# A decoder step over a paged cache: key pages loaded by SP, page by page, in place of POOL's indirect DMAs

## The chip, the cores and the metric

One Trainium2 chip, one core of it. The metric is the device time of one execution of the whole program in microseconds. Before the change the median of three runs is 803.05 us (800.71 to 804.64).

## The reference

One layer of a decoder trunk, for a prompt of 256 tokens and for 8 sample sequences of 8 new tokens each, with shared weights (model width 1024, 16 heads of 64).

- An adaLN conditioning vector of each sequence gives shift, scale and gate (w_ada, 1024 x 6144). A pre-RMSNorm and a modulation follow, then one input projection (w_in).
- Two groups of 8 heads: FoX, which is causal attention with a cumulative log-forget bias, and MoBA, which is block-sparse attention (three best past blocks of 256 by q . mean(k), and the own block) with a T5 bias.
- The prompt attends to itself. Each sample sequence attends to its new tokens and to 1024 cached ones that lie in 8 pages of 128 tokens: `cache_fox_k[page_table]`, and the same for the fox values, the moba keys and the moba values. The caches have 80 physical pages; `page_table` (8 x 8 integers) says which page of which sequence lies where. A page of one head group is 128 tokens x 512 floats, 256 KB. A sequence reads 8 pages x 4 caches, 8 MB.
- Group norms, the output projection w_out, then a mixture of 32 experts (top 1 group, top 2 experts in it), and a final norm.

All in float32. Outputs are the two y, and the new keys, values and log-forget rows.

## The kernel before, in words

The five engines run programs written out by hand, each in its own order; counting semaphores tie them together. A wait stops its engine and all that stands behind it there, SP's and POOL's DMA issues included.

A large SBUF tile, `ring`, has three slots of 32 KB a partition. Slot 0 holds in turn input weights, three parts of w_ada, then the cached keys of one sequence (fox in its first half, moba in its second), then w_out. Slots 1 and 2 end up holding the cached values of even and odd sequences. After the attention the whole ring is cut into four expert slots.

A half of slot 0 is laid out as partition p, quarter q, 2048 floats: partition 32a + l holds four consecutive tokens (4l to 4l + 3, 8 KB) of page 4q + a. The transfers before the change are indirect DMAs of POOL (`load_rows`, L497 to L503): one for each q, with one row number for each of the 128 partitions, from the table `v_row` that DVE works out of the page table (L941 to L944). So one such DMA moves 1 MB, 128 rows of 8 KB from four pages. `load_keys(p)` (L505) issues two for fox and two for moba keys of sequence p, `load_values(p)` (L513) four for its values. POOL's order is keys 0, values 0, values 1, a wait for the moba outputs of the prompt and a memset, keys 1, and then keys p and values p for p from 2 to 7 (L521 to L530).

What frees the buffers: keys of sequence 0 wait until the w_ada part in slot 0 has been used (`ring_free[0]` 4, by PE at L1383). The fox keys of sequence p wait for `kt_tp` 16(p - 1) + 8, that is until PE has turned the fox keys of p - 1, and the moba keys until it has turned the moba keys of p - 1. Values of p wait for `v_done` p - 1, the end of `pair_values(p - 2)`.

PE's loop over the sequences (L1652 to L1659): `pair_scores(p)` (L1599 to L1607) multiplies the queries with the turned keys; `turn_keys(p + 1)` (L1579 to L1591) waits for the key semaphores `k_in[g]`, then transposes 32 tiles of 128 x 128 a group into PSUM, eight banks, each of which ACT (fox, L702) or DVE (moba, L1098) copies out; `turn_pair(p)` transposes the probabilities; `pair_values(p)` (L1620 to L1637) multiplies them with the values. So keys of p + 1 are taken in while p's softmax runs, one sequence ahead.

SP issues the weights: w_ada and w_in up to the fourth w_ada load from the loop part (L395), which waits for `ring_free[1]`; then it sleeps until all keys are turned (`kt_tp` 128, L397), issues w_out, and the experts. Where the expert loop needs an address from a register, SP's DMA carries a register move (L421 to L424). A register load from SBUF (`value_load`) is used by POOL at L544, once for each expert.

Narrow transfers elsewhere in the program: at L537 POOL scatters the 320 token rows of 4 KB, twice over, by six indirect DMAs of 128, 128, 64, 128, 128 and 64 rows; at L564 it gathers such rows into SBUF by six of 128, 128, 128, 128, 64 and 64 rows; at L489 it loads a bias table with four direct DMAs, each into 32 partitions (0 to 31, 32 to 63, and so on) in rows of 1 KB, 256 KB each.

Of the kernel before, what the change touches and what calls it, by code (L numbers as in the profile page):

```python
# [31 lines left out]
NB = 8  # L32
# [8 lines left out]
PAGES = 8  # L41
# [82 lines left out]
def trunk_kernel(nc, ins, outs):  # L124
# [4 lines left out]
    n_phys = cache_fox_k.shape[1]  # L129
    cache_k, cache_v = [cache_fox_k, cache_moba_k], [cache_fox_v, cache_moba_v]  # L130
# [8 lines left out]
    with ExitStack() as ctx:  # L139
        def sb(name, shape, dt=F32):  # L140
            return ctx.enter_context(nc.sbuf_tensor(name, shape, dt))
# [10 lines left out]
        slot = [ring[:, i * SLOT:(i + 1) * SLOT] for i in range(RS)]  # L152
# [33 lines left out]
        table = tables[0:1, :]  # L186
        page_no = sb("page_no", [P, 1], I32)
        v_row = sb("v_row", [P, 2 * NB], I32)

        def region(a, n):  # L190
# [120 lines left out]
        k_in = [sem(f"k_in{g}") for g in range(2)]  # L311
        v_in = [sem(f"v_in{i}") for i in range(2)]
        ring_free = [sem(f"ring_free{i}") for i in range(RS)]
        exp_in = [sem(f"exp_in{i}") for i in range(ES)]
        exp_free = [sem(f"exp_free{i}") for i in range(ES)]
        table_in, cst_in, c_in, par_in, x_in, small_in = [sem(n) for n in (
            "table_in", "cst_in", "c_in", "par_in", "x_in", "small_in")]
# [12 lines left out]
        S = {n: sem(n) for n in names}  # L330
# [31 lines left out]
        @block.sync  # L362
        def _(sp):
            sp.dma_start(c_row[0:1, :], c_prompt).then_inc(c_in, 16)
            sp.dma_start(c_row[1:NSEQ, :], c_sample).then_inc(c_in, 16)
            sp.dma_start(cst[:], consts[:, 0:NCONST]).then_inc(cst_in, 16)
            ada = w_ada[0].rearrange("(k p) e -> p k e", p=P)
            win = w_in[0].rearrange("(k p) e -> p k e", p=P)

            def weights(i):  # L370
                return slot[i].rearrange("p (k e) -> p k e", k=KC)

            def load_ada(m):
                sp.dma_start(weights(ADA_SLOT[m]), ada[:, :, m * D:(m + 1) * D]).then_inc(ring_in[ADA_SLOT[m]], 16)

            sp.dma_start(weights(1)[:, 0:4], ada[:, 0:4, 0:D]).then_inc(ring_in[1], 16)
            sp.wait_ge(x_in, 32)
            sp.wait_ge(par_in, 16 * 5)
            sp.dma_start(weights(1)[:, 4:], ada[:, 4:, 0:D]).then_inc(ring_in[1], 16)
            sp.dma_start(weights(2)[:, 0:4], ada[:, 0:4, D:2 * D]).then_inc(S["ada_half"], 16)  # L380
            sp.dma_start(weights(2)[:, 4:], ada[:, 4:, D:2 * D]).then_inc(ring_in[2], 16)
            sp.dma_start(weights(0), win[:, :, 0:D]).then_inc(ring_in[0], 16)
            sp.wait_ge(ring_free[1], 1)
            sp.dma_start(weights(1)[:, :, 0:W], win[:, :, 1024:1536]).then_inc(ring_in[1], 16)
            sp.dma_start(weights(1)[:, :, W:], win[:, :, 1544:2056]).then_inc(ring_in[1], 16)
            sp.wait_ge(ring_free[2], 1)
            sp.dma_start(weights(2), win[:, :, 2056:3080]).then_inc(ring_in[2], 16)
            sp.wait_ge(ring_free[0], 1)
            load_ada(2)
            sp.wait_ge(ring_free[0], 2)  # L390
            load_ada(3)
            sp.wait_ge(ring_free[0], 3)
            load_ada(4)
            sp.wait_ge(ring_free[1], 2)
            load_ada(5)  # L395

            sp.wait_ge(S["kt_tp"], 16 * NB)  # L397
            sp.dma_start(slot[0].rearrange("p (k e) -> p k e", k=KC),
                         w_out[0].rearrange("(k p) e -> p k e", p=P)).then_inc(S["wo_in"], 16)

            def load_expert(e, k, inc):
                sp.dma_start(w1_of[k], w1[0, e].rearrange("(p k) n -> p k n", p=P)).then_inc(inc, 16)
                sp.dma_start(w3_of[k], w3[0, e].rearrange("(p k) n -> p k n", p=P)).then_inc(inc, 16)
                sp.dma_start(w2_of[k], w2[0, e].rearrange("(k p) n -> p k n", p=P)).then_inc(inc, 16)

            sp.wait_ge(S["v_done"], NB)
            load_expert(0, 0, exp_in[0])
            load_expert(1, 1, exp_in[1])
            sp.wait_ge(S["wo_read"], 1)
            load_expert(2, 2, exp_in[2])  # L410
            load_expert(3, 3, exp_in[3])

            sp.wait_ge(S["h_out"], 16 * 6)
            hv = scr_h.rearrange("(j p) d -> p j d", p=P)
            sp.dma_start(h_rows[:, 0:2], hv[:, 0:2]).then_inc(S["h_in0"], 16)
            sp.dma_start(h_rows[:, 2:], hv[:, 2:]).then_inc(S["h_in1"], 16)

            def expert_at(w, e, pat):
                return w[0, bass.ds(e, 1)].rearrange(pat, p=P)

            def load_expert_dyn(e, k, inc):  # L421
                sp.dma_start(w1_of[k], expert_at(w1, e, "o (p k) n -> p (o k) n")).then_inc(inc, 16)
                sp.dma_start(w3_of[k], expert_at(w3, e, "o (p k) n -> p (o k) n")).then_inc(inc, 16)
                sp.dma_start(w2_of[k], expert_at(w2, e, "o (k p) n -> p (o k) n")).then_inc(inc, 16)  # L424

            with sp.Fori(0, NE // ES - 1) as turn:
                for k in range(ES):
                    sp.wait_ge(exp_free[k], turn + 1)
                    load_expert_dyn(turn * ES + ES + k, k, exp_in[k])
            sp.wait_ge(S["tabs"], 1)  # L430
            nov = sp.value_load(nov_i[0:1, 0:1], min_val=0, max_val=MAXOV)
            with sp.If(nov > 0):
                with sp.Fori(0, nov) as i:
                    e = sp.value_load(ov_i[0:1, bass.ds(i + MAXOV, 1)], min_val=0, max_val=NE - 1)
                    sp.wait_ge(exp_free[0], i + NE // ES)
                    load_expert_dyn(e, 0, S["ov_in"])

            sp.wait_ge(S["out_fox"], 16 * 8)
            sp.wait_ge(S["out_moba"], 16 * 6)
            sp.wait_ge(S["fin_out"], 16 * 3)  # L440
# [3 lines left out]
        def _(pool):  # L444
# [49 lines left out]
            pool.wait_ge(S["f_ready"], 1)  # L494
            nc.gpsimd.memset(q_blk[:, 0], 0.0).then_inc(S["q_zero"], 1)

            def load_rows(cache, dst, p, inc):  # L497

                rows = cache[0].rearrange("r (l t) h d -> (r l) (t h d)", t=4)
                for q in range(2):  # L500
                    pool.indirect_dma_start(dst[:, 2048 * q:2048 * q + 2048], None, rows,  # L501
                                            bass.IndirectOffsetOnAxis(v_row[:, 2 * p + q:2 * p + q + 1], 0)
                                            ).then_inc(inc, 16)  # L503

            def load_keys(p):  # L505
                for g in range(2):
                    if p == 0:
                        pool.wait_ge(ring_free[0], 4)
                    else:
                        pool.wait_ge(S["kt_tp"], 16 * (p - 1) + 8 * (g + 1))  # L510
                    load_rows(cache_k[g], slot[0][:, 4096 * g:4096 * g + 4096], p, k_in[g])

            def load_values(p):  # L513
                if p < 2:
                    pool.wait_ge(ring_free[1 + p], 3 - p)
                else:
                    pool.wait_ge(S["v_done"], p - 1)
                for g in range(2):
                    load_rows(cache_v[g], slot[1 + p % 2][:, 4096 * g:4096 * g + 4096], p, v_in[p % 2])

            pool.wait_ge(S["v_row"], 4)  # L521
            load_keys(0)
            load_values(0)
            load_values(1)
            pool.wait_ge(S["out_moba"], 16 * 6)
            nc.gpsimd.memset(q_blk[:, 1], 0.0).then_inc(S["q_zero"], 1)
            load_keys(1)
            for p in range(2, NB):
                load_keys(p)
                load_values(p)  # L530


# [24 lines left out]
            with pool.If(nov > 0):  # L557
                with pool.Fori(0, nov) as i:
                    r = pool.value_load(ov_i[0:1, bass.ds(i, 1)], min_val=0, max_val=ASSIGN)
# [782 lines left out]
        def _(pe):  # L1342
# [235 lines left out]

            def turn_keys(p):  # L1579
                for g in range(2):  # L1580
                    pe.wait_ge(k_in[g], 16 * 2 * (p + 1))
                    kd = slot[0][:, 4096 * g:4096 * g + 4096].rearrange("p (q t n) -> p q t n", q=2, t=4)
                    for k in range(8):
                        c, q = k // 2, k % 2
                        if g == 1 and k < 4:
                            pe.wait_ge(S["kt_fox"], 8 * p + k + 5)
                        elif k >= 4:
                            pe.wait_ge(S["kt_moba" if g else "kt_fox"], 8 * p + k - 3)
                        for t in range(4):
                            last = tp(ps[4 + k % 4][:, t * P:(t + 1) * P], kd[:, q, t, c * P:(c + 1) * P], ident)  # L1590
                        last.then_inc(S["kt_tp"], 1)  # L1591
# [253 lines left out]
```

## Time and profile before

| | |
|---|---|
| median of three runs | 803.05 us |
| the profiled execution | 803.05 us, its span 801.0 us, granted clock 0.911 |
| busy in the span | PE 640.7 us, DVE 298.8, ACT 181.2, POOL 112.9 |
| bytes moved | 238.94 MB, mean 298 GB/s |
| direct queue of SP (q1) | 145.80 MB, 45.3% of the 16 engines' time |
| POOL's queue (q0) | 77.33 MB, 25.8% |
| ACT's queue (q10) | 15.28 MB, 5.4% |

The span is the time between the first and the last recorded instruction; the run's time has about 2 us more around it. The busy share of an engine is an average over stages of very different kind, so the stretch that a change touches has to be looked at by itself. Of the 16 DMA engines the profile gives a busy share (their packets' time over the time; it can come out slightly above 1 in a short stretch) and the bytes moved; the two together tell how fast a busy engine moves bytes. The cached attention lies between 220 and 413 us.

### The profile page before, as it was taken

How to read it: one execution, taken by the hardware profiler on the slowest of the kernel's cores; microseconds unless marked ns; L12 is line 12 of the kernel's file. 1: busy time of each engine (PE TensorE's matmuls, PEld its weight loads, DVE VectorE, ACT ScalarE, POOL GpSimd, SP SyncE). 2: the span in 40 equal slices, each digit the busy share in tenths (PEclk: the TensorE clock that was granted, in tenths of full speed). 3: DMA queues.
4: the chain of work that ended last, by engine and by line, in shares of the span. 5: the costliest groups of instructions: out<-in, count | busy, mean ns of one | idle time of the engine just before them, and what ended most of it. 6: DMA issues, size and time to landing. Idle time of an engine off the chain costs nothing.

```text
span 801.0 us, 11372 instructions
## 1 busy us (share of the span) xinstructions
PE 640.7 (80%) x4340; PEld 380.3 (47%) x4340; DVE 298.8 (37%) x764; ACT 181.2 (23%) x473; POOL 112.9 (14%) x147
## 2 busy tenths in 40 slices
PE   4799999997698888889768988687777878787720
PEld 2356556643475555555335774444343434343400
DVE  2503110225844454553324247252424242423217
ACT  2211000004742333333040134211111111111113
POOL 3021200111023323332000003010000000000020
PEclk9989999999999999999988976799999899999975
DMA  9997787956059999999534073469999999999843
GB/s 318 408 372 257 247 296 274 389 210 256 21 210 329 353 367 360 369 374 368 214 139 177 0 316 126 163 258 419 422 417 421 418 422 418 420 419 420 337 124 102
DMA packets 51148, 238.94 MB, mean 298 GB/s; under 512 B 5555, under 2 KB 5740, under 8 KB 34597
## 3 DMA queue, kind: packets, MB, share of 16 engines
q1 hardware_dynamic: 30226, 145.80, 45.3%
q0 software_dynamic: 12784, 77.33, 25.8%
q10 hardware_dynamic: 8098, 15.28, 5.4%
q8 instruction: 27, 0.44, 0.2%
q14 instruction: 13, 0.10, 0.0%
HBM read 220.51 MB, written 17.87 MB: 298 GB/s over the span
## 4 chain that ended last, share of the span: by engine, by line
PE 49%; DMA 27%; DVE 15%; ACT 3%; issue 2%; SPq 1%; POOL 1%; ACTq 1%; POOLq 0%; DVEq 0%
DMA ring<-w 19%; PE ps L1484 9%; PE ps L1758 8%; PE ps L1488 5%; PE ps L1671 5%; PE ps L1629 4%; DVE work L1098 4%; DMA ring<-w_in 4%; PE ps L1607 3%; PE ps L1767 2%; PE ps L1383 2%; PE ps L1599 2%; PE ps L1590 1%; DVE p_half L1111 1%; DMA ring<-cache_moba_k,v_row 1%
## 5 line engine op out<-in xcount | busy, mean ns | idle before, releaser
L1758 PE MATMUL ps<-ring,work 128*64 128x256 f32 x1024 | 134.2, 422 | 28.3 <-DMA ring<-w 24.5
L1758 PEld LDWEIGHTS ps<-ring,work 128*64 128x64 f32 x1024 | 81.8, 151 | 72.0 <-issue 45.9
L1484 PE MATMUL ps<-xh,ring 128*128 128x320 f32 x256 | 73.4, 446 | 6.9 <-DMA ring<-w_in 6.9
L1283 DVE TENSOR_SCALAR work<-work 128x128 f32<-128x128 f32 x32 | 15.7, 489 | 159.7 <-ACT work L785 159.7
L1590 PE MATMUL ps<-cst,ring 128*128 128x128 f32 x512 | 63.7, 281 | 3.2 <-DVE work L1098 2.5
L1484 PEld LDWEIGHTS ps<-xh,ring 128*128 128x128 f32 x256 | 49.6, 197 | 29.0 <-DMA ring<-w_in 7.1
L1590 PEld LDWEIGHTS ps<-cst,ring 128*128 128x128 f32 x512 | 57.3, 143 | 9.3 <-DVE work L1098 7.5
L1767 PE MATMUL ps<-ring,work 128*64 128x512 f32 x256 | 60.6, 593 | 0.7 <-ACT work L789 0.4
L547 POOL COPY work<-work 128x512 f32 x32 | 19.6, 614 | 228.0 <-PE ps L1758 211.0
L702 ACT COPY work<-ps 128x512 f32<-128x512 f32 x64 | 32.5, 622 | 79.5 <-PE ps L1590 79.5
L785 ACT ACTIVATE work<-ps 128x128 f32<-128x128 f32 x32 | 8.9, 277 | 153.6 <-PE ps L1758 153.6
L1488 PE MATMUL ps<-ring,xh 128*128 128x512 f32 (+1 forms) x96 | 42.4, 595 | 0.0
L1098 DVE COPY work<-ps 128x512 f32<-128x512 f32 x64 | 39.0, 681 | 6.1 <-PE ps L1590 5.9
L1671 PE MATMUL ps<-xh,ring 128*128 128x320 f32 x128 | 37.7, 460 | 4.4 <-DVE xh L1167 4.4
L1629 PE MATMUL ps<-ring,work 128*32 128x256 f32 x512 | 35.9, 442 | 0.9 <-ACT work L720 0.7
L949 DVE TENSOR_SCALAR work<-ps 128x320 f32<-128x320 f32 (+2 forms) x11 | 6.0, 545 | 81.3 <-PE ps L1484 54.6
L1671 PEld LDWEIGHTS ps<-xh,ring 128*128 128x128 f32 x128 | 26.0, 204 | 16.1 <-issue 7.0
L501 POOL DMA_INDIRECT ring<-cache_fox_k,v_row x16 | 15.1, 943 | 120.7 <-PE ps L1383 60.1
L1283 DVE RECIPROCAL work<-work 128x128 f32<-128x128 f32 x32 | 30.5, 953 | 1.1
L1762 PE MATMUL ps<-cst,work 128*128 128x128 f32 x32 | 10.5, 328 | 24.3 <-DVE work L1284 24.3
L1607 PE MATMUL ps<-work 128*32 128x512 f32 x256 | 29.8, 592 | 0.0
L1767 PEld LDWEIGHTS ps<-ring,work 128*64 128x64 f32 x256 | 18.7, 137 | 23.2 <-issue 18.0
(330 smaller groups left out, 787.9 us busy)
## 6 DMA issues: line engine op xcount, KB each, us to landing
ring<-w SPq DMA_DIRECT2D x96, 1024.0 KB, 13.8
ring<-w_ada SPq DMA_DIRECT2D x4, 4096.0 KB, 13.4
ring<-w_ada SPq DMA_DIRECT2D x4, 2048.0 KB, 13.6
ring<-w_in SPq DMA_DIRECT2D x2, 4096.0 KB, 34.4
scr_y<-work ACTq DMA_DIRECT2D x64, 128.0 KB, 6.1
ring<-w_in SPq DMA_DIRECT2D x2, 2048.0 KB, 28.4
ring<-w_out SPq DMA_DIRECT2D x1, 4096.0 KB, 13.7
scr_y<-work POOLq DMA_DIRECT2D x1, 2304.0 KB, 15.2
```

What stands on the lines that cost most here:

```text
L547: nc.gpsimd.tensor_copy(h_cur[:, par], h_sort[:, :, bass.ds(r, BLK)]).then_inc(S["hx"], 1)
L702: nc.scalar.copy(kt[0][:, c, 512 * q:512 * q + 512].rearrange("p (a t x) -> p t a x", a=2, t=4), ps[4 + k % 4][:, :].rearrange("p (t a x) ...
L1098: nc.vector.tensor_copy(kt[1][:, c, 512 * q:512 * q + 512].rearrange("p (a t x) -> p t a x", a=2, t=4), ps[4 + k % 4][:, :].rearrange("p ( ...
L1283: steps = [lambda: ts(s, s, 1.0, None, ALU.add), lambda: nc.vector.reciprocal(s, s), lambda: tt(s, s, a, ALU.mult), lambda: tt(hid[:, par, ...
L1484: last = mm(ps[r % 4][:, 0:NT], wv[:, k, col:col + P], hT[:, k, :], start=(k == 0), stop=(k == KC - 1))
L1488: last = mm(ps[r % 4][0:n, :], hT[:, k, t0:t0 + n], wv[:, k, col:col + W], start=(k == 0), stop=(k == KC - 1))
L1590: last = tp(ps[4 + k % 4][:, t * P:(t + 1) * P], kd[:, q, t, c * P:(c + 1) * P], ident)
L1607: last = mm(ps[q][32 * c:32 * c + 32, :], q_blk[:, g, p, c, :], kt[g][:, c, 512 * q:512 * q + 512], start=False, stop=(g == 1))
L1629: mm(ps[3][32 * c:32 * c + 32, 0:2 * P].rearrange("p (g n) -> p g n", g=2), p_turn[:, q, t, 32 * c:32 * c + 32], vv[:, q, t, :, c * P:(c + ...
L1671: last = mm(ps[2 + m % 4][:, 0:NT], wv[:, k, m * P:(m + 1) * P], oT[:, k, :], start=(k == 0), stop=(k == KC - 1))
L1758: last = mm(o, h_cur[:, par, c, :], w[:, c, f], start=(c == 0), stop=(c == KC - 1))
L1767: last = mm(ps[2 + par][BLK * hf:BLK * hf + BLK, :], hid_t[:, par, f, :], w2_of[k][:, f, 512 * hf:512 * hf + 512], start=(f == 0), stop=(f ...
```

## The change

The key loads go from POOL to SP, and from indirect DMAs to plain ones. SP loads the eight page numbers of a sequence from the page table in SBUF into registers, waits as POOL did, and issues for each group of heads eight DMAs of one page: 32 partitions x 8 KB, 256 KB. They stand behind the fourth w_ada load of the loop part and ahead of the wait for w_out. Each key semaphore now counts 8 DMAs a sequence, where it counted 2. The values stay with POOL as they were; `load_rows` is written out inside `load_values`.

```diff
@@ SP, behind load_ada(5)
+            sp.wait_ge(table_in, 16)
+            def load_keys(p):
+                pages = [sp.value_load(table[0:1, p * PAGES + a:p * PAGES + a + 1], min_val=0, max_val=n_phys - 1)
+                         for a in range(PAGES)]
+                for g in range(2):
+                    kd = slot[0][:, 4096 * g:4096 * g + 4096].rearrange("p (q n) -> p q n", q=2)
+                    if p == 0:
+                        sp.wait_ge(ring_free[0], 4)
+                    else:
+                        sp.wait_ge(S["kt_tp"], 16 * (p - 1) + 8 * (g + 1))
+                    for a, page in enumerate(pages):
+                        sp.dma_start(kd[32 * (a % 4):32 * (a % 4) + 32, a // 4, :],
+                                     cache_k[g][0, bass.ds(page, 1)].rearrange("r (l t) h d -> (r l) (t h d)", t=4)
+                                     ).then_inc(k_in[g], 16)
+            for p in range(NB):
+                load_keys(p)
             sp.wait_ge(S["kt_tp"], 16 * NB)
@@ POOL
-            def load_rows(cache, dst, p, inc):
-                rows = cache[0].rearrange("r (l t) h d -> (r l) (t h d)", t=4)
-                for q in range(2):
-                    pool.indirect_dma_start(dst[:, 2048 * q:2048 * q + 2048], None, rows,
-                                            bass.IndirectOffsetOnAxis(v_row[:, 2 * p + q:2 * p + q + 1], 0)
-                                            ).then_inc(inc, 16)
-            def load_keys(p):
-                for g in range(2):
-                    if p == 0:
-                        pool.wait_ge(ring_free[0], 4)
-                    else:
-                        pool.wait_ge(S["kt_tp"], 16 * (p - 1) + 8 * (g + 1))
-                    load_rows(cache_k[g], slot[0][:, 4096 * g:4096 * g + 4096], p, k_in[g])
             def load_values(p):
...
+                    rows = cache_v[g][0].rearrange("r (l t) h d -> (r l) (t h d)", t=4)
+                    for q in range(2):
+                        at = 4096 * g + 2048 * q
+                        pool.indirect_dma_start(slot[1 + p % 2][:, at:at + 2048], None, rows,
+                                                bass.IndirectOffsetOnAxis(v_row[:, 2 * p + q:2 * p + q + 1], 0)
+                                                ).then_inc(v_in[p % 2], 16)
             pool.wait_ge(S["v_row"], 4)
-            load_keys(0)
             load_values(0)
             load_values(1)
             pool.wait_ge(S["out_moba"], 16 * 6)
             nc.gpsimd.memset(q_blk[:, 1], 0.0).then_inc(S["q_zero"], 1)
-            load_keys(1)
             for p in range(2, NB):
-                load_keys(p)
                 load_values(p)
@@ PE, turn_keys
-                    pe.wait_ge(k_in[g], 16 * 2 * (p + 1))
+                    pe.wait_ge(k_in[g], 16 * PAGES * (p + 1))
```

## Rows read from the trace of the kernel before

**Rows 1.** The page: 40 slices of 20 us, DMA share in tenths, GB/s.
```profile
DMA  9997787956059999999534073469999999999843
GB/s 318 408 372 257 247 296 274 389 210 256 21 210 329 353 367 360 369 374 368 214 139 177 0 316 126 163 258 419 422 417 421 418 422 418 420 419 420 337 124 102
```

**Rows 2.** The chain of waits, first handover: start us, us, what.
```profile
231.34 8.95 DMA ring<-cache_moba_k,v_row
...
240.34 0.67 PE ps L1590 x4
```

**Rows 3.** PE idle before L1590 (key turns), 226 to 262 us: us, times.
```profile
  DMA ring<-cache_moba_k,v_row: 1.5, 2
```

**Rows 4.** Timeline of PE: start us, us, engine, line, operation, count.
```profile
220.79 9.03 PE L1590 MATMUL ps<-cst,ring 128*128 128x128 f32 x64
...
258.31 5.40 PE L1590 MATMUL ps<-cst,ring 128*128 128x128 f32 x48
...
282.02 5.40 PE L1590 MATMUL ps<-cst,ring 128*128 128x128 f32 x48
...
374.23 5.40 PE L1590 MATMUL ps<-cst,ring 128*128 128x128 f32 x48
```

**Rows 5.** Timeline of POOL; in brackets the idle time before and its releaser.
```profile
145.09 1.01 POOL L501 DMA_INDIRECT ring<-cache_fox_k,v_row  x1 [60.10 <-PE ps L1383]
...
226.43 0.94 POOL L501 DMA_INDIRECT ring<-cache_fox_k,v_row  x1 [22.45 <-PE ps L1590]
...
262.24 0.94 POOL L501 DMA_INDIRECT ring<-cache_fox_k,v_row  x1 [5.60 <-PE ps L1590]
...
266.86 0.94 POOL L501 DMA_INDIRECT ring<-cache_moba_k,v_row  x1 [2.44 <-PE ps L1590]
```

**Rows 6.** Windows: stretch, us, engines' busy us, then PEclk, DMA share, GB/s.
```profile
258.31:374.23 115.92, 104.11 (x1017) 65.72 (x1016) 52.01 (x141) 39.89 (x115) 37.47 (x40) 0.96 0.94 363
```

**Rows 7.** DMA queues, 258 to 374 us: packets, MB, share.
```profile
q0 software_dynamic: 5767, 42.00, 93.4%
```

**Rows 8.** Source line L422 (expert loads) on SP: duration ns min/median/max.
```profile
L422 SPq DMA_DIRECT2D ring<-w x28: 332/333/371, 526.5 to 740.1; - x28
```

**Rows 9.** Source line L544, the register loads of POOL: duration ns min/median/max.
```profile
L544 POOLq TENSOR_LOAD <-start_i x32: 283/288/503, 514.9 to 738.4; - x32
```

**Rows 10.** Windows, keys of sequence 1 alone in flight: columns as in rows 6.
```profile
226.00:232.00 6.00, 6.00 (x42) 4.61 (x40) 4.87 (x8) 1.45 (x4) 3.48 (x4) 1.00 0.61 216
232.00:236.00 4.00, 4.00 (x50) 1.17 (x49) 0.00 (x0) 0.00 (x0) 0.27 (x1) 1.00 1.00 397
```

**Rows 11.** Windows, scatters of L537 and gathers of L564: columns as in rows 6.
```profile
496.00:497.00 1.00, 1.00 (x2) 0.34 (x2) 0.90 (x4) 0.23 (x1) 0.69 (x2) 0.50 0.85 197
...
500.00:501.00 1.00, 1.00 (x3) 0.23 (x1) 0.93 (x3) 0.58 (x1) 0.00 (x0) 0.50 0.82 217
...
781.00:782.00 1.00, 0.00 (x0) 0.00 (x0) 0.97 (x1) 0.00 (x0) 0.00 (x0) 0.50 1.09 340
782.00:783.00 1.00, 0.00 (x0) 0.00 (x0) 1.00 (x1) 0.00 (x0) 0.00 (x0) 0.50 0.99 193
```

**Rows 12.** Windows, the four 32-partition loads of L489: columns as in rows 6.
```profile
81.00:82.00 1.00, 1.00 (x5) 0.72 (x4) 0.84 (x4) 0.00 (x0) 1.00 (x3) 1.00 1.13 246
82.00:83.00 1.00, 1.00 (x6) 0.69 (x5) 0.21 (x2) 0.00 (x0) 1.00 (x3) 1.00 1.01 205
```

**Rows 13.** Value matmuls of two sequences (timeline of PE), and a window.
```profile
293.51 5.10 PE L1629 MATMUL ps<-ring,work 128*32 128x256 f32 x64
...
339.67 3.66 PE L1629 MATMUL ps<-ring,work 128*32 128x256 f32 x64 [0.22 <-ACT work L720]
...
270.00:276.00 6.00, 6.00 (x76) 3.06 (x69) 0.48 (x1) 1.02 (x4) 0.32 (x1) 0.78 0.91 366
```

More of the change, by code:

```diff
@@ L518, in load_values @@
                 for g in range(2):
-                    load_rows(cache_v[g], slot[1 + p % 2][:, 4096 * g:4096 * g + 4096], p, v_in[p % 2])
+                    rows = cache_v[g][0].rearrange("r (l t) h d -> (r l) (t h d)", t=4)
[4 more added lines that the diff above has]
+                                                ).then_inc(v_in[p % 2], 16)
             pool.wait_ge(S["v_row"], 4)
-            load_keys(0)
             load_values(0)
```

## The prediction

> **What bounds the kernel now.** I began with the page's strip of forty slices [rows 1]: from slice 11 (220 us) to slice 18 (380 us) the DMA line stands at 9 while 329 to 374 GB/s move; that is the attention over the paged cache, and the only stretch that the change touches heavily. Then the chain of waits at its start [rows 2]: the one place where a key transfer sets the pace is the first handover, where the moba keys of sequence 1 are issued at 231.34, land 8.95 us later, and PE turns them at 240.34. Over this handover PE waited 1.5 us in all for moba keys [rows 3]. After that PE and DVE set the pace: PE's `turn_keys` begins at 258.31, 282.02, ..., 374.23 [rows 4], that is five sequences in 115.92 us, 23.18 us each.
>
> The key loads seem to have room: fox keys are issued at 262.24, moba keys at 266.86, and PE takes them at 282.02 and some 4 us later [rows 4, 5]. But the stage's own row [rows 6] says how little the DMA side has: the sixteen engines are busy 0.94 of the 115.92 us and move 363 GB/s; the POOL queue alone moved 42.00 MB in 258 to 374 [rows 7], 8.4 MB a sequence, half keys and half values. So of each 23.18 us, 21.8 are DMA time and 1.4 are free. Whatever makes a key byte cost more engine time than before fills this gap at once.
>
> **The change, part by part.** *Removed:* four indirect key DMAs a sequence on POOL (1 MB each, 128 partitions x 8 KB; 32 in all, each 0.94 us [rows 5]). POOL isn't on the path here: each of its issues in the steady part follows its releaser directly. Worth nothing, because the wait is PE's and is kept.
>
> *Added on SP:* 64 register loads and 128 page DMAs of 256 KB (32 partitions x 8 KB). A DMA with a register address costs SP 0.33 us in the expert loop [rows 8], with its register moves I take 0.45; eight a group make 3.6 us, against 2.2 us for POOL's two. A register load from SBUF is 0.29 us, 0.50 at most [rows 9]; with the register steps behind it I bound one by 1 us, so eight cost at most 8 us. They stand in SP's queue behind a sequence's moba issues and ahead of the next fox wait: from 266.86 + 3.6 = 270.5 to the next release, one period after 262.24, at 285.4, SP has 15 us idle. Hidden; if a load took over 1.9 us it would show. Behind the waiting SP there is only w_out, which waits for the last keys anyway. Issuing costs between 0 and (3.6 - 2.2) = 1.4 us, once, at the first handover; I take 0 since the transfer there is the longer.
>
> *Moved:* keys of sequence 0 go into SP's own ring behind the fourth w_ada load; POOL issues them today at 145.09 [rows 5] and PE takes them at 220.79 [rows 4], 75 us later, so even at half rate they are hidden. `load_keys(1)` no longer stands behind POOL's wait for the moba outputs and its memset, but it waited until 226.43 for PE [rows 5], far later than both: 0. Values keep queue, order and waits.
>
> *The shape of the transfers, the term that counts.* Before, one DMA wrote all 128 partitions. Now each writes 32, and eight stand in a row in one ring: partitions 0-31, 32-63, 64-95, 96-127, and again. What does that do to the rate? The trace has no 32-partition load with 8 KB rows, so I bound it. Above: as the indirect key loads alone run today, 397 GB/s at share 1.00 [rows 10]. The near rows are two. First, transfers of 64 partitions with 4 KB rows: of the six scatters at L537 the third and the sixth cover the 64 sample rows, and the rate falls to 197 and 217 GB/s with the engines still 0.85 and 0.82 busy; the last two gathers at L564 are of 64 rows as well, and as they are alone in flight the rate goes from 340 to 193 GB/s at a share of 0.99 [rows 11]. The engines are as busy as before and move half. Second, the only 32-partition loads into SBUF, the four at L489 over the same four groups of partitions in the same order: 246 and 205 GB/s at shares of 1.13 and 1.01, so 218 and 203 per full share [rows 12]; their rows are 1 KB, which may be a part of this. I take 218 GB/s for the page DMAs, the upper of these two and the middle of the 193 to 238 that I keep as ends (238 is 10% above 218, for the shorter packets).
>
> The Trainium skill, "SBUF: State Buffer", section "Door 1: The DMA port swizzle", says that partitions 0 to 31, and 0 to 63 too, reach only 8 of the 16 ports by which DMA enters SBUF, with 189 GB/s measured at 1 MiB against 328 for 128 partitions, and 218 as the asymptote. The 193 GB/s at full share [rows 11] agrees. By its asymptote the sum below comes out the same. The Trainium skill's "DMA: Bandwidth & Descriptors", section "Issuing engines are not separate DMA queues", adds that transfers from SP, ACT and GpSimd run on the same 16 engines, so that leaving POOL saves issue time alone; no row here tests that for keys.
>
> *The sum.* Engine time a sequence: values 4.19 MB at the stage's 387 GB/s (363 / 0.94) = 10.8 us; keys 4.19 MB at 218 = 19.2 us. Together 30.0 against a period of 23.18: the stage becomes DMA bound. Absolutely: the first key bytes after the release at 226.43 move at about 228.7 (1.3 MB moved by 232 [rows 10], 3.3 us at 397). From there the engines never run dry until the last keys are in: seven key sets (1 to 7) x 19.2 = 134.4, and values of 2 to 6 whole and half of 7 ahead of them, 5.5 x 10.8 = 59.4. The moba keys of sequence 7 are in at 228.7 + 134.4 + 59.4 = 422.5. PE came to them at 377.8: in the piece that begins at 374.23, 32 of the 48 transposes are fox, 3.6 of its 5.40 us [rows 4]. Delay 44.7 us. Everything behind (pair 7, w_out, router, experts) is a serial chain from there and shifts whole; w_out is issued by the same keys, so it keeps its distance. Values of 7 are used only after the scores, the softmax and the turn of sequence 7, far longer than the 5 us that half a set still takes: hidden. PE's clock may fall in its longer idle times, but it is then not what ends last.
>
> The profiled execution took 803.05 us (span 801.0), which is also the median of the three runs. 803.05 + 44.7 = 848 us. With 238 GB/s a key set is 17.6 us: 228.7 + 123.2 + 59.4 - 377.8 = +33.5, 837 us; with 193 it is 21.7: +62, 865 us. That is this case's own range.
>
> **The rivals.** *A, the halves fill each other (chance 0.15).* Value packets in flight beside key packets, and engines that run ahead onto the other half of the partitions, keep all of SBUF's inlets in use; then the stage stays within 21 us of DMA a sequence and only the first handover, where keys are alone, is slow: 228.7 + 19.2 = 247.9 for moba against 240.3, +7.6: 811 us. For it: fox keys have 20 us and moba keys 19 us from issue to use. Against it: at L489 all four groups of partitions were in flight and the rate was still about 220.
>
> *B, the shape costs nothing (0.10).* The half rates at L537 and L564 are those of the indirect kind with 4 KB rows, not of the partitions. The page DMAs then run at 397 to 419; keys of 1 would land at 228.7 + 4.19 MB / 397 GB/s = 239.3 instead of 240.3, and the steady part doesn't change. At most the 1.5 us that PE waited go: 801.5 to 803, no change. Against: those rows and L489 are three different shapes and kinds (store, gather, direct load), and have in common only that not all partitions take part.
>
> *C, faster (0.04).* Keys cost nothing, as in B, and the moved issues change PE's pauses so that its clock isn't lowered. In the steady part some periods are 22.4 us and others 23.8: the 64 value matmuls of a sequence take 3.66 us in some and about 5.0 in the others, where the granted clock of the stretch is 0.78 [rows 13], a mean between its two levels of 2.4 and 1.2 GHz. Five of the eight sequences are of the slow kind; were all eight fast, 5 x 1.35 = 6.7 us would go, 796 us. It decides if no DMA wait is left and the pause ahead of the turn of the probabilities gets shorter; against it, the change touches neither of the engines that make this pause.
>
> *D, worse than half (0.06).* The 32 rows are dealt out so that several engines meet at the same partitions, or fewer than sixteen engines take part: with a further quarter lost (my estimate, no row has it) 218 becomes 160 GB/s, 26.2 us a set, 228.7 + 183.4 + 59.4 - 377.8 = +94: 897 us.
>
> **How the numbers follow.** The main case has 0.65. B is within 0.5% (4 us, about what a measurement of this kernel can tell from no change), C is faster, the rest slower: 0.04, 0.10 and 0.15 + 0.65 + 0.06 = 0.86. The range for 8 in 10 takes the main case's 837 to 865 and reaches down to A: 808 to 868; B, C and D lie outside with 0.20 together, and the main case's own tails are small beside that.
>
> **What would show it.** Right: in the strip, DMA at 9 and 250 to 290 GB/s from slice 11 to 20; PE idle before L1590 on `ring<-cache_moba_k` for some 6 to 7 us in each sequence; periods of about 30 us; key DMAs landing 10 to 20 us after their issue, not 8 to 9; windows with keys alone at 200 to 240 GB/s at a share near 1. A shows instead periods of 23 us with one long wait at 240; B shows keys alone at about 400. Wrong altogether: SP late with its issues (gaps between page DMAs far above 0.45 us, fox issued long after its release), or a shift outside 226 to 430 us.

## The result, and the profile after

The changed kernel takes 859.53 us (median of four runs, 851.69 to 861.75) against 801.88 us in the same comparison: ratio 1.069, 95% interval 1.063 to 1.075. The profiled execution took 853.24 us, 50.2 us more than the profiled one of before; it is near the fast end of their spread, and the readings below are of it.

The page, 40 slices of 21.3 us, counted from 0; slices 11 to 20 hold the cached attention, which lay in slices 11 to 18 of 20 us in [rows 1]:

```profile
DMA  9997689954399999999971607338999999999933
GB/s 322 407 375 207 236 306 362 234 225 195 74 221 294 241 265 265 249 265 300 268 281 65 279 0 297 125 147 333 420 421 417 422 418 420 421 418 421 385 107 116
```

The DMA line stands at 9 in slices 11 to 19, as it did in slices 12 to 18 before (slice 11 of [rows 1] is at 5 with 210 GB/s; the prediction counted it in). The bytes fell from 329 to 374 GB/s to 221 to 300. Slices 28 to 36, the expert weights, move 417 to 422 GB/s as they did. The timeline of PE at `turn_keys` (now L1595), with the idle time in front and its releaser in brackets; it answers to [rows 4]:

```profile
238.25 3.71 PE L1595 MATMUL ps<-cst,ring 128*128 128x128 f32 x32 [2.11 <-DMA ring<-cache_fox_k]
247.86 5.62 PE L1595 MATMUL ps<-cst,ring 128*128 128x128 f32 x32 [5.89 <-DMA ring<-cache_moba_k]
...
267.10 5.40 PE L1595 MATMUL ps<-cst,ring 128*128 128x128 f32 x48
...
307.41 6.54 PE L1595 MATMUL ps<-cst,ring 128*128 128x128 f32 x32 [14.15 <-DMA ring<-cache_moba_k]
...
334.19 5.13 PE L1595 MATMUL ps<-cst,ring 128*128 128x128 f32 x32 [3.29 <-DMA ring<-cache_moba_k]
...
355.68 3.71 PE L1595 MATMUL ps<-cst,ring 128*128 128x128 f32 x32 [2.37 <-DMA ring<-cache_fox_k]
374.43 5.48 PE L1595 MATMUL ps<-cst,ring 128*128 128x128 f32 x32 [15.04 <-DMA ring<-cache_moba_k]
...
417.68 3.66 PE L1595 MATMUL ps<-cst,ring 128*128 128x128 f32 x32
431.28 6.05 PE L1595 MATMUL ps<-cst,ring 128*128 128x128 f32 x32 [9.94 <-DMA ring<-cache_moba_k]
```

Added up, PE stood still for 52.8 us in front of this line for key transfers, about the whole loss. In the kernel before it was one wait of 0.63 us:

```profile
240.34 3.89 PE L1590 MATMUL ps<-cst,ring 128*128 128x128 f32 x32 [0.63 <-DMA ring<-cache_moba_k,v_row]
```

(The 1.5 us of [rows 3] count the same wait twice, once for PE's matmuls and once for its weight loads (PEld), which the profile lists apart.) The turns of sequences 2 and 7 begin at 267.10 and 417.68, five periods in 150.6 us, 30.1 us each against 23.18. The waits are uneven: none at 267.10, 14 us for the next.

Windows (us, busy us of PE, PEld, DVE, ACT and POOL, granted clock, DMA share, GB/s): keys of sequence 0 alone; twice keys of sequence 1 with no values in flight (in the second window the fox keys of 2 are queued behind them); a part of the longest wait but one; and the whole stretch from the first key bytes of sequence 1 to the last of 7:

```profile
150.00:155.00 5.00, 5.00 (x21) 3.53 (x21) 0.86 (x3) 0.00 (x0) 0.00 (x0) 1.00 1.02 221
...
230.00:236.00 6.00, 6.00 (x55) 2.13 (x54) 1.59 (x3) 0.00 (x0) 0.00 (x0) 1.00 1.04 225
242.00:246.00 4.00, 0.00 (x0) 0.00 (x0) 0.00 (x0) 3.08 (x12) 0.00 (x0) 0.87 1.03 223
...
300.00:307.00 7.00, 0.00 (x0) 0.00 (x0) 0.00 (x0) 0.00 (x0) 0.00 (x0) 0.50 1.02 267
...
228.00:431.28 203.28, 139.24 (x1322) 94.43 (x1321) 71.54 (x188) 53.81 (x156) 22.56 (x24) 0.88 1.02 263
```

The keys alone move at 221 to 225 GB/s with every engine busy; [rows 10] had 397. And from 228 to 431 us the engines are never idle: the stage is DMA bound, as [rows 6] with its 0.94 let one fear. PE's clock fell in its waits, to 0.50 of full speed (1.2 GHz) between 300 and 307 us, and the 32 turns behind each wait for moba keys took 5.1 to 6.5 us, where they took 3.89 before. The queues over this stretch (packets, MB, share of the sixteen engines' time), SP's with the keys and POOL's with the values:

```profile
q1 hardware_dynamic: 5358, 29.22, 60.2%
q0 software_dynamic: 3282, 23.97, 41.0%
```

SP's side of it, the issues of sequence 1 and the register loads (duration in ns, min/median/max):

```profile
226.41 3.81 SPq L409 DMA_DIRECT2D ring<-cache_fox_k  x8
230.32 3.61 SPq L409 DMA_DIRECT2D ring<-cache_moba_k  x8
...
L400 SPq TENSOR_LOAD <-tables x64: 183/267/469, 137.5 to 388.5; - x64
```

SP issues at the instant at which POOL did (226.43 in [rows 5]) and needs 0.47 us for one DMA. It is not late.

### The profile page after: what moved, and what is told of

Its sections match the earlier page's. It is cut to its first block, busy times and chain, and to the rows that moved or that the text cites. A ratio compares the mean times of both kernels' runs of the same rounds, so it can differ in the third digit from the quotient of the medians.

```text
span 851.5 us, 11852 instructions
## 1 busy us (share of the span) xinstructions
PE 642.2 (75%) x4340; PEld 387.6 (46%) x4340; DVE 300.8 (35%) x764; ACT 181.0 (21%) x473; POOL 83.1 (10%) x115
## 4 chain that ended last, share of the span: by engine, by line
PE 41%; DMA 40%; DVE 8%; SPq 4%; ACT 3%; issue 2%; POOL 1%; ACTq 1%; POOLq 0%; DVEq 0%
DMA ring<-w 18%; DMA ring<-cache_moba_k 14%; PE ps L1489 8%; PE ps L1763 7%; PE ps L1676 4%; PE ps L1595 4%; DMA ring<-w_in 3%; PE ps L1493 3%; SPq L409 3%; PE ps L1772 2%; PE ps L1634 2%; PE ps L1388 2%; DMA ring<-w_ada 2%; PE ps L1612 1%; DVE work L1103 1%
## 5 line engine op out<-in xcount | busy, mean ns | idle before, releaser
L1595 PE MATMUL ps<-cst,ring 128*128 128x128 f32 x512 | 72.0, 307 | 53.6 <-DMA ring<-cache_moba_k 48.3
L1595 PEld LDWEIGHTS ps<-cst,ring 128*128 128x128 f32 x512 | 67.7, 161 | 57.9 <-DMA ring<-cache_moba_k 49.5
L1103 DVE COPY work<-ps 128x512 f32<-128x512 f32 x64 | 40.8, 686 | 60.9 <-PE ps L1595 60.8
L525 POOL DMA_INDIRECT ring<-cache_fox_v,v_row x16 | 15.1, 946 | 282.2 <-PE ps L1639 183.8
L1634 PE MATMUL ps<-ring,work 128*32 128x256 f32 x512 | 32.9, 414 | 1.5 <-ACT work L725 1.5
L1676 PEld LDWEIGHTS ps<-xh,ring 128*128 128x128 f32 x128 | 25.2, 198 | 15.6 <-issue 6.1
L801 ACT COPY work<-ps 64x512 f32<-64x512 f32 x32 | 18.5, 579 | 49.0 <-PE ps L1772 49.0
```

Source lines behind the costliest of these rows:

```text
L1103: nc.vector.tensor_copy(kt[1][:, c, 512 * q:512 * q + 512].rearrange("p (a t x) -> p t a x", a=2, t=4), ps[4 + k % 4][:, :].rearrange("p ( ...
L1634: mm(ps[3][32 * c:32 * c + 32, 0:2 * P].rearrange("p (g n) -> p g n", g=2), p_turn[:, q, t, 32 * c:32 * c + 32], vv[:, q, t, :, c * P:(c + ...
L1676: last = mm(ps[2 + m % 4][:, 0:NT], wv[:, k, m * P:(m + 1) * P], oT[:, k, :], start=(k == 0), stop=(k == KC - 1))
```

## The experiments

The theory at this point, S: a DMA into a compact group of neighbouring partitions moves at about 220 GB/s with all engines busy, whoever issues it, and this surplus of engine time fills a stage that had 1.4 us to spare. The rival Q: it is something else about SP's page DMAs, their queue, their number and size, the register addresses or the scattered pages.

**One queue, one form at a time.** `e1_fixed_128`:

```diff
-                    for a, page in enumerate(pages):
-                        sp.dma_start(kd[32 * (a % 4):32 * (a % 4) + 32, a // 4, :],
-                                     cache_k[g][0, bass.ds(page, 1)]...
+                    for q in range(2):
+                        sp.dma_start(kd[:, q, :], cache_k[g][0, PAGES * p + 4 * q:PAGES * p + 4 * q + 4]...
```

> Keys stay on SP, but without the page table: two plain DMAs of 1 MB a group into all 128 partitions (8 KB rows, pages 8p to 8p+7 in place of the table's). The 64 register loads are left out. Theory S (a transfer into a compact group of 32 partitions moves at about 220 GB/s with all engines busy, whoever issues it): keys alone move at 390 GB/s or more, no key wait of PE above 3 us, 800 to 806 us. Theory Q (SP's direct queue serves cached keys worse than POOL's, because it is shared with nothing and taken in ring order): 850 us or more.

Measured: 801.91 us, ratio 0.998 (0.996 to 1.001). Windows of its trace, keys of sequence 1 alone and then the steady stretch:

```profile
236.00:240.00 4.00, 4.00 (x45) 2.07 (x38) 1.29 (x3) 0.74 (x2) 0.00 (x0) 1.00 1.01 428
...
258.00:374.00 116.00, 104.28 (x1023) 65.60 (x1019) 52.00 (x140) 39.92 (x115) 18.87 (x21) 0.96 0.91 364
```

SP's queue carries cached keys at 428 GB/s when they are alone, and beside POOL's values the stage moves 364 GB/s, as before. SP's queue as such costs nothing.

`e2_fixed_32` differs from it only in the cut:

```diff
+                    for a in range(PAGES):
+                        sp.dma_start(kd[32 * (a % 4):32 * (a % 4) + 32, a // 4, :],
+                                     cache_k[g][0, PAGES * p + a:PAGES * p + a + 1]...
```

> The same fixed pages as in the run before, but cut as in the changed kernel: eight DMAs of 256 KB a group, each into 32 neighbouring partitions, 8 KB rows, constant addresses, no register loads. Theory S: keys alone 220 GB/s, 850 to 862 us, as the changed kernel. If register addresses, register loads or scattered pages were the cause: about 803 us.

Measured: 856.75 us, ratio 1.066 (1.060 to 1.073), the whole loss, with no register in it. The same windows:

```profile
230.00:236.00 6.00, 6.00 (x54) 2.05 (x54) 1.50 (x3) 0.00 (x0) 0.00 (x0) 1.00 1.04 224
...
258.00:374.00 116.00, 77.99 (x748) 52.80 (x741) 38.09 (x103) 29.97 (x87) 14.99 (x16) 0.86 1.02 267
```

That leaves the number and size of the DMAs against the partitions that they write.

**The same pages, the same number and size, all partitions.** `e3_page_128` keeps the page table and the order of the keys, and puts one token in each partition:

```diff
-                        sp.dma_start(kd[32 * (a % 4):32 * (a % 4) + 32, a // 4, :],
-                                     ...rearrange("r (l t) h d -> (r l) (t h d)", t=4)
+                        sp.dma_start(slot[0][:, 4096 * g + W * a:4096 * g + W * a + W],
+                                     ...rearrange("r l h d -> (r l) (h d)")
@@ the copies out of PSUM, on ACT and on DVE
-   ps[4 + k % 4][:, :].rearrange("p (t a x) -> p t a x", a=2, t=4)
+   ps[4 + k % 4][:, :].rearrange("p (a x t) -> p t a x", a=2, t=4)
```

> The change with another layout and the same result: SP loads the pages by register address, eight DMAs of 256 KB a group as in the changed kernel, but each page goes into all 128 partitions, one token (2 KB) a partition. ACT and DVE put the columns in order as they copy the turned keys out of PSUM (inner step 4). Theory S: keys alone 380 GB/s or more, no key wait above 3 us; the time is that of before plus what the strided copies cost (64 on DVE, of which eight a sequence lie on the path; nothing if the step is free), 800 to 810 us. If the number or size of the DMAs were the cause: 840 us or more.

Measured: 803.53 us, ratio 1.001 (0.998 to 1.004). In its trace:

```profile
230.00:236.00 6.00, 6.00 (x55) 2.13 (x54) 1.61 (x3) 0.00 (x0) 0.00 (x0) 1.00 0.99 350
...
L1103 DVE COPY work<-ps x64: 677/680/692, 226.7 to 389.7; 128x512 f32<-128x512 f32 x64
```

Every part of Q is in this kernel, 128 page DMAs of 256 KB with register addresses, and the loss is gone. The keys alone fell short of the 380 GB/s that I had set, at 350; the one wait of PE for keys is 1.1 us long. The strided copy costs nothing: 680 ns on DVE and 618 on ACT, against 680 and 619 before. It isn't faster than the kernel before either.

`e4_step_4` changes a single index of the changed kernel:

```diff
-                        sp.dma_start(kd[32 * (a % 4):32 * (a % 4) + 32, a // 4, :],
+                        sp.dma_start(kd[a % 4:P:4, a // 4, :],
```

> The changed kernel with one difference: page a of four goes to partitions a, a+4, a+8, ... a+124 in place of 32a to 32a+31 (the keys so lie in a wrong order; all sizes, counts, queues and the work are the same). Theory S in the form 'what counts is how many groups of partitions one DMA reaches': 32 partitions spread over all 128 move at 380 GB/s or more, 800 to 808 us. In the form '32 partitions are too few, wherever they lie': as the changed kernel, 850 us or more. Between (820 to 840): the engines meet at the same partitions a part of the time.

Measured: 803.45 us, ratio 1.002 (0.998 to 1.005). Keys of sequence 1, at first, at the end of their transfer and over both:

```profile
230.00:236.00 6.00, 6.00 (x54) 2.69 (x56) 2.48 (x5) 0.00 (x0) 0.00 (x0) 1.00 0.92 305
236.00:240.00 4.00, 4.00 (x40) 3.15 (x33) 2.82 (x7) 2.33 (x5) 0.00 (x0) 1.00 1.01 404
228.00:240.00 12.00, 12.00 (x109) 7.78 (x107) 7.30 (x15) 2.76 (x7) 0.00 (x0) 1.00 0.92 320
```

So 32 partitions are not too few. It matters where they lie: 32 partitions spread over all 128 take 320 GB/s at a share of 0.92, which is 348 for full engines, and 404 at the end; 32 neighbours take 225 with the engines full. The first window, 305, is under the 380 that I had set, as in `e3_page_128`. Over the same 12 us that kernel has 340 GB/s at 0.98 (347 for full engines) and `e1_fixed_128`, with DMAs of 1 MB, 340 at 0.84 (405). So the small DMAs may cost a little by themselves, whatever their rows, but no time came of it.

**Is it the half, the neighbours or the number?** `e9_step_2` takes every second partition of one half, `e10_64` all 64 of a half:

```diff
-  kd[32 * (a % 4):32 * (a % 4) + 32, a // 4, :]
+  kd[64 * (a % 4 // 2) + a % 2:64 * (a % 4 // 2) + 64:2, a // 4, :]                          # e9_step_2
+  slot[0][64 * (a % 2):64 * (a % 2) + 64, 4096 * g + 1024 * (a // 2):4096 * g + 1024 * (a // 2) + 1024]   # e10_64
```

> The changed kernel with each page in 32 partitions two apart: pages 0 and 1 of four in the even and odd ones of 0 to 63, pages 2 and 3 in those of 64 to 127 (keys in a wrong order; sizes and counts the same). Twice as many neighbourhoods of four partitions are reached as by 32 neighbours, but only one half of the partitions by each DMA. Theory P (the half 0-63 or 64-127 sets it: a DMA has at most half the rate unless it reaches both): keys alone 220 GB/s, 845 to 862 us. Theory N (how densely the partitions lie sets it): keys alone 300 GB/s or more, 803 to 825 us.

> The changed kernel with each page in 64 neighbouring partitions (0 to 63 or 64 to 127), two tokens or 4 KB a partition (keys in a wrong order; number and size of the DMAs the same). Theory P: as the changed kernel, keys alone 210 to 230 GB/s, 845 to 862 us, as the 64-row scatters and gathers of the kernel before moved 193 to 217 GB/s. Theory W (the rate goes with the number of partitions a DMA writes): twice the rate of 32, 803 to 810 us.

Measured: 859.08 us (1.072, 1.055 to 1.089) and 841.05 us (1.050, 1.042 to 1.058). Keys of sequence 1 alone, with step 2:

```profile
230.00:236.00 6.00, 6.00 (x59) 2.48 (x57) 2.00 (x4) 0.00 (x0) 0.00 (x0) 1.00 1.01 217
```

and in 64 neighbours:

```profile
230.00:236.00 6.00, 5.52 (x52) 1.58 (x51) 1.37 (x3) 0.00 (x0) 0.00 (x0) 1.00 1.04 233
```

A DMA that stays in one half, 0 to 63 or 64 to 127, gets little over half the rate: 217 GB/s with 32 partitions two apart, 225 with 32 neighbours, 233 with all 64. Spreading inside the half is of no use, and twice as many partitions gain 4%. No run puts a compact piece across the boundary of 64, so the boundary itself rests on these three and on the step of four.

With all 64 partitions the rate was just above the 210 to 230 that I had written, and 841 us lay under the 845. Of the 18 us between it and `e9_step_2`, more than half stands in the values. POOL's queue, 228 to 380 us, in the changed kernel and in `e10_64`:

```profile
q0 software_dynamic: 2276, 16.68, 39.0%
...
q0 software_dynamic: 2304, 16.78, 34.2%
```

By these rows a value set of 4.19 MB took 14.9 us of engine time beside 32 neighbours (8 KB rows) and 13.0 beside 64 (4 KB rows), while a key set went from 18.0 to 17.6 (22.13 MB at 62.4%, 24.44 MB at 67.5%). That is 2.3 us a sequence, some 14 to 16 us in six or seven. Why the values are cheaper there stays open.

The Trainium skill, "SBUF: State Buffer", section "Door 1: The DMA port swizzle", has partitions 0 to 63 behind 8 of the 16 ports, no more than 0 to 31 reach, and 218 GB/s as the asymptote of both. The traces agree nearly: 217, 225 and 233 GB/s, the last two 3 and 7% above that figure, at shares of 1.01 to 1.04.

**Can the two halves fill each other?** This was the prediction's rival A. `e5_order` issues the pages of a group in the order 0, 2, 1, 3, 4, 6, 5, 7:

```diff
-                    for a, page in enumerate(pages):
+                    for a, page in [(a, pages[a]) for a in (0, 2, 1, 3, 4, 6, 5, 7)]:
```

> The changed kernel, with SP issuing the eight pages of a group in the order 0, 2, 1, 3, 4, 6, 5, 7, so that neighbouring DMAs of the one ring go to different halves of the partitions (0-63 and 64-127) in place of two and two. Theory R (each engine works off its ring in order, so all sixteen are in the same page at the same time, whatever the order): no change, 850 to 862 us, keys alone 220 GB/s. Theory H (a pool of several DMAs in flight, which fills both halves as soon as they are mixed): 805 to 835 us.

`e6_two_rings` leaves SP the pages of partitions 0 to 63, and POOL issues the others by plain DMAs at its old place (`load_upper`, with a semaphore of its own; PE waits for both semaphores):

```diff
-                    for a, page in enumerate(pages):
+                    for a, page in [(a, pages[a]) for a in (0, 1, 4, 5)]:
@@ POOL
+            def load_upper(p):
+                ...
+                    for a in (2, 3, 6, 7):
+                        pool.dma_start(kd[32 * (a % 4):32 * (a % 4) + 32, a // 4, :], ...).then_inc(k_up[g], 16)
```

> Pages 0, 1, 4, 5 (partitions 0-63) from SP as in the changed kernel, pages 2, 3, 6, 7 (partitions 64-127) by plain DMAs from POOL at the place where the kernel before had its key loads; every DMA still 32 partitions x 8 KB, 256 KB. Theory R: two rings are served turn about, so both halves are written at the same time: keys alone at 350 GB/s or more, 803 to 815 us. If 32 partitions a DMA are too few, wherever the others go: 850 us or more. POOL issues for some 13 us a sequence, which is under its 23.

Measured: 848.60 us (1.058, 1.052 to 1.064) and 842.11 us (1.051, 1.045 to 1.056). The first is just under the range of theory R, far above that of H, and 11 us under the changed kernel: the order gives a little back (its keys alone moved at 227 GB/s; over 228 to 380 us a key set took 17.1 us of engine time, 22.98 MB at 61.8%, against 18.0). The second lies in neither of its two ranges. It refuted what R said of two queues, and with it what I thought of how an engine shares its time. The keys of sequence 1 with both queues full:

```profile
230.00:236.00 6.00, 5.43 (x52) 1.54 (x50) 1.37 (x3) 0.00 (x0) 1.47 (x3) 1.00 1.02 246
```

SP issued its half from 225.7 and POOL the other from 226.2, both had issued the last by 231.5, and together they move 246 GB/s, not 350. Narrow DMAs of different halves in flight together don't add up to a wide one. A likely reason is that the sixteen engines take their turns in step, all in the one half and then all in the other, but no record here shows in which half an engine is, so this stays open. The Trainium skill's "DMA: Bandwidth & Descriptors", section "Rules for kernel authors", says of two transfers to disjoint halves that they share the same engines and that one transfer over 128 partitions is the better way; 246 against 397 GB/s agrees.

**Does engine time add up as the sum had it?** `e7_no_values` takes the other traffic away, `e8_half_dose` halves the narrow part:

```diff
-            for p in range(2, NB):
-                load_values(p)                                         # e7_no_values; PE waits for 64 alone
...
-  kd[32 * (a % 4):32 * (a % 4) + 32, a // 4, :]                       # e8_half_dose
+  (kd[a % 4:P:4, a // 4, :] if g == 0 else kd[32 * (a % 4):32 * (a % 4) + 32, a // 4, :])
```

> The changed kernel without the value loads of sequences 2 to 7 (they use the values of 0 and 1; PE's work is the same). Engine time theory: the key sets alone cost 19 us a sequence at 221 GB/s, under the period of 23.2, so only the first handover is late, by 6 to 9 us: 808 to 813 us, key DMAs at 220 GB/s throughout. If each narrow group was late by its own latency, values or not: 840 us or more.

> The changed kernel with fox pages spread over partitions a, a+4, ... a+124 (in a wrong order, as in the run with step 4) and moba pages left in 32 neighbours. Engine time theory: moba 9.5 us, fox 5.3, values 10.8 to 12.7 (they are dearer beside narrow keys): 25.6 to 27.5 us a sequence against 23.2; six times that and 3 us for the first handover: 820 to 832 us, DMA share of the stage 1.0. If only the latency of a group counted (moba keys have 19 us from issue to use and need 12): 803 to 808 us.

Measured: 811.90 us (1.012, 1.007 to 1.017) and 823.47 us (1.026, 1.019 to 1.034), both inside their ranges. SP's queue without the values, 228 to 380 us, and then PE's only two waits for keys at `turn_keys`:

```profile
q1 hardware_dynamic: 5260, 28.81, 86.9%
...
239.32 5.38 PE L1593 MATMUL ps<-cst,ring 128*128 128x128 f32 x32 [1.92 <-DMA ring<-cache_fox_k]
248.93 5.38 PE L1593 MATMUL ps<-cst,ring 128*128 128x128 f32 x32 [4.23 <-DMA ring<-cache_moba_k]
```

28.81 MB in 0.869 x 152 us is 218 GB/s of engine time, what the sum had taken. Without the other traffic the half rate costs 9 us, with both waits in the first handover; with the values beside it, in the same stage, it costs 58. (Its 803 us of comparison are the kernel before with its values; wide keys without values were not run.) The two queues of the half dose, over 228 to 380 us:

```profile
q1 hardware_dynamic: 4698, 25.73, 60.2%
q0 software_dynamic: 2669, 19.48, 37.2%
```

Here the values have 345 GB/s of engine time (19.48 MB in 0.372 x 152 us), between the 387 of the kernel before and the 288 (23.97 MB in 0.410 x 203 us) of the changed one. With two executions, 819.6 and 827.3 us, there is a loss, of 1.9 to 3.4%, but its size is rough.

## Why the prediction was right, and where a term was off

- *The bound:* right. The spare 1.4 us of DMA time a sequence was the figure that decided, and the stage turned DMA bound at once (share 1.02 from 228 to 431 us). `e7_no_values` shows the other side: with the values gone, PE waits for keys in the first handover alone.
- *Issue, register loads, order, leaving POOL:* right at 0. The register loads take 0.27 us, issues 0.47 us each, and `e1_fixed_128` shows that SP in POOL's place is neither better nor worse.
- *The rate of the page DMAs:* 218 GB/s forecast; 221 to 225 measured at shares of 1.02 to 1.04, and 218 of engine time in `e7_no_values`. The rows that gave it were the 64-row scatters and gathers and the table loads [rows 11, 12]. What the prediction named as their common part, that not all partitions take part, is only half of it: `e4_step_4` leaves out 96 of the 128 in each DMA and costs no time. What counts is that a transfer stays in one half.
- *The first handover:* the working of rival A had the moba keys in at 247.9; PE took them at 247.86. But A itself, 811 us, was wrong: nothing filled up behind it. B (about 400 GB/s) and D (160) are out by the 221 to 225. The 1.5 us that B could win at most were in truth PE's 0.63.
- *The sum:* the last keys were forecast at 422.5 and came at 431.28. The step that failed is the price of the values, 10.8 us a sequence, carried over from the kernel before as if the mix didn't matter. In the queue rows of the changed kernel 23.97 MB of values took 0.410 x 203 = 83.2 us, 14.6 us a set, where 387 GB/s would make it 61.9 in all. The keys were cheaper than when alone: 29.22 MB took 0.602 x 203 = 122.2 us, 17.5 a set, where 218 GB/s would make it 134.0. So the same bytes, 195.9 us by the two prices, took 203.3: 7.4 of the 8.8 us by which the last keys were late. The rest is mainly that 5.7 value sets stood ahead of them and not 5.5. That the sum came this near is in part luck, since the two prices missed in opposite directions. How two queues divide an engine between them, no row here shows.
- *The time:* 848 forecast, 859.5 measured, 853 in the profiled execution. There the 44.7 us of the forecast became 44.7 + 8.8 at the last keys, and 3.0 came back behind them (from PE's turn of the last moba keys to the end of the span it is 801.0 - 377.8 = 423.2 us before and 851.5 - 431.3 = 420.2 after): 50.5 against the measured 50.2. The changed kernel's runs spread from 851.7 to 861.8 us, where the kernel before has 800.4 to 804.6, and the median is 6 us above the profiled execution. The nearest trace of a long one is that of `e2_fixed_32`, the same cut, which took 859.88: its last moba keys came at 434.05, 2.8 us later, and 424.0 us followed, as before the change. So the 3.0 us look like chance of one execution; what sets the rest of the spread stays open.
- *What would show it:* periods of 30 us came (30.1), keys alone at 200 to 240 GB/s too (221 to 225), and GB/s of 250 to 290 in the strip nearly (221 to 300). The landing 10 to 20 us after the issue is not in the changed kernel's trace; that of `e2_fixed_32` has 15.6 us for fox and 15.9 for moba pages. The 6 to 7 us of waiting in each sequence did not come: it is 0 to 17 us, uneven. A likely reason, not shown by itself, is that a sequence's moba keys are issued once PE is done with the last ones, and what values stand in the other queue then is a matter of phase.

## What to carry to other kernels

Before cutting a load into pieces, look at the DMA share of its stage and at the partitions that one piece writes: a piece that stays in partitions 0 to 63 or in 64 to 127 costs the engines nearly double, and the sixteen engines are common to all queues, so that the bill is paid by whatever transfer is late next. If pages must come one by one, lay each over all partitions. One token a partition, with the order undone in a copy that is there anyway, was free in this kernel; every fourth partition was as fast, but `e4_step_4` leaves the keys in a wrong order, and undoing that was not tried. A stage in which every wait is short but the DMA share is 0.94 has next to no slack, here 1.4 us in 23.

## What the runs showed of the hardware that I had not expected

- Transfers into one half make those over all partitions beside them dearer, and get cheaper themselves: the indirect value loads had 387 GB/s of engine time in the kernel before and 23.97 MB / 83.2 us = 288 beside compact keys; the keys had 218 alone and 29.22 MB / 122.2 us = 239 beside values.
- Two queues that write one half each reach 246 GB/s together; one queue with a step of four in the partition index of each DMA, 305 to 404.
- The same 256 KB pages over all partitions, alone in flight, move at 347 GB/s for full engines, with rows of 2 KB or of 8 KB; 1 MB DMAs at 405.
- A PSUM read with an inner step of four float32 costs neither DVE (680 ns for 128x512) nor ACT (618 ns) anything.
